# Layer norm sums of the convolution's tiles 0 and 1 by accumulating matmuls, and a third store buffer, in a hybrid recurrence and convolution block

**Profile.** One profiled execution on the slowest core, in us unless ns is written; L12 is line 12 of the kernel. 1 busy time (PEld: TensorE's weight loads), 2 busy tenths in 40 slices (PEclk: granted clock), 3 DMA queues, 4 the chain that ended last, 5 costly groups with the idle time before them and its releaser, 6 DMA issues.

```text
span 2390.4 us, 39922 instructions; the slowest of 8 cores (2376.0 to 2390.4 us)
## 1 busy us (share of the span) xinstructions
PE 2289.6 (96%) x14083; PEld 1138.7 (48%) x14328; DVE 1143.7 (48%) x1836; ACT 974.7 (41%) x1280; POOL 457.5 (19%) x548
## 2 busy tenths in 40 slices
PE   7999999999999988899999999999999999999997
PEld 3555455555555543344444444444444444444443
DVE  4556555555666676534443443533633623621513
ACT  3667677666776764230341241231222223211210
POOL 1111111111100422220320311411411410400301
PEclk8999999999999999999999999999999999999999
DMA  7777899898997568553674664664664663553441
GB/s 222 112 119 122 156 152 147 155 152 155 177 167 230 167 203 279 185 205 137 229 225 144 224 209 151 234 197 161 212 209 156 217 220 135 194 199 145 157 170 66
DMA packets 118947, 424.06 MB, mean 177 GB/s; under 512 B 9936, under 2 KB 42832, under 8 KB 89552
## 3 DMA queue, kind: packets, MB, share of 16 engines
q1 hardware_dynamic: 103168, 370.80, 48.4%
q0 software_dynamic: 15584, 50.70, 16.3%
HBM read 430.20 MB, written 70.58 MB: 209 GB/s over the span
## 4 chain that ended last, share of the span: by engine, by line
PE 84%; ACT 5%; DMA 5%; issue 3%; DVE 2%; POOL 1%; SPq 0%; DVEq 0%; ACTq 0%; POOLq 0%
PE pst L489 83%; DMA ys<-sb_y 4%; ACT L516 1%; ACT sb_F L516 1%; PE pst L501 1%; DVE sb_F L846 1%; DMA sb_W<-w2b 1%; SPq L568 0%; POOL sb_crstd L525 0%; DMA sb_stg<-xt 0%; ACT sb_rs L516 0%; ACT sb_y L546 0%; ACT sb_sg L516 0%; ACT sb_osq L516 0%; DVE sb_R L534 0%
## 5 line engine op out<-in xcount | busy, mean ns | idle before, releaser
L489 PE MATMUL pst<-sb_hT,sb_W 128*128 128x512 bf16 x2761 | 610.4, 380 | 7.6 <-ACT sb_hT L546 4.7
L489 PE MATMUL pst<-sb_xT,sb_W 128*128 128x512 bf16 x2485 | 590.2, 384 | 20.8 <-ACT sb_F L516 4.8
L489 PEld LDWEIGHTS pst<-sb_hT,sb_W 128*128 128x128 bf16 x2816 | 276.2, 98 | 339.1 <-issue 9.2
L516 ACT ACTIVATE sb_q<-pst 128x512 f32<-128x512 f32 x296 | 175.8, 595 | 632.4 <-PE pst L489 621.9
L489 PEld LDWEIGHTS pst<-sb_xT,sb_W 128*128 128x128 bf16 x2560 | 247.5, 99 | 312.7 <-issue 32.4
L489 PE MATMUL pst<-sb_W,sb_xT 128*128 128x256 bf16 (+1 forms) x1995 | 356.8, 328 | 17.6 <-ACT sb_F L516 5.7
L489 PE MATMUL pst<-sb_W,sb_actb 128*128 128x512 bf16 x1380 | 307.0, 379 | 1.5
L525 DVE TENSOR_TENSOR sb_actb<-sb_q,pst 128x512 bf16<-128x512 f32 x176 | 121.0, 687 | 385.9 <-PE pst L489 379.5
L489 PEld LDWEIGHTS pst<-sb_W,sb_xT 128*128 128x128 bf16 x2048 | 197.5, 98 | 141.8 <-issue 26.4
L489 PEld LDWEIGHTS pst<-sb_W,sb_actb 128*128 128x128 bf16 x1408 | 137.2, 98 | 162.8
L534 DVE SCALAR_TENSOR_TENSOR sb_q<-sb_q,pst 128x512 f32<-128x512 f32 x120 | 82.4, 687 | 255.6 <-PE pst L489 255.5
(11 more groups left out here) (103 smaller groups left out, 2168.3 us busy)
## 6 DMA issues: line engine op xcount, KB each, us to landing
sb_W<-w2b SPq DMA_DIRECT2D x208, 1024.0 KB, 6.6
sb_T<-tabb SPq DMA_DIRECT2D x64, 632.0 KB, 9.0
w2b<-w POOLq DMA_DIRECT2D x54, 512.0 KB, 13.9
ys<-sb_y SPq DMA_DIRECT2D x64, 256.0 KB, 8.9
sb_cpre<-ys SPq DMA_DIRECT2D x32, 512.0 KB, 5.9
sb_R<-x SPq DMA_DIRECT2D x8, 2048.0 KB, 10.0
out<-sb_R SPq DMA_DIRECT2D x31, 512.0 KB, 10.1
sb_W<-w2b SPq DMA_DIRECT2D x16, 768.0 KB, 4.5
```

The costliest lines, as they stand in the source:

```text
L489: i = e.matmul(o, lhsT=l, rhs=r, start=s0, stop=s1)
L516: P.add("act", lambda e: e.activation(out=out, in_=in_, func=func, **kw), ks(in_, scale, bias) + list(er), (ks(out) if wkeys is None else ...
```

**Starting point.**

| what | value |
|---|---|
| time, median of 3 executions | 2396.59 us (2393.91 to 2712.07) |
| profiled execution, its own time | 2391.95 us |
| span of its slowest core | 2390.4 us (cores 2376.0 to 2390.4) |
| TensorE (PE) busy | 2289.6 us, 96% of the span |
| VectorE (DVE) busy | 1143.7 us, 48% |
| ScalarE (ACT) busy | 974.7 us, 41% |
| GpSimd (POOL) busy | 457.5 us, 19% |
| chain that ended last | PE 84%, ACT 5%, DMA 5% (stores of the convolution's output 4%), issue 3% |

**Task.**

```python
proj = h @ w_in                                   # (B,S,8192): q, f, i, o_gate, glu_v, glu_g, gate_a, gate_b
# mixer A: gated linear recurrence in chunks of 64 frames, 8 heads, state 128x128
o = hgrn2_recurrence(q, k, v, g)
o = rms_norm(o, hg_norm_g) * silu(o_gate)
y_a = o @ w_hg_out
# mixer B: convolution module
u = glu_v * sigmoid(glu_g)
u = causal_depthwise_conv(u, conv_w, conv_b)      # 31 taps
u = silu(layer_norm(u, conv_ln_g, conv_ln_b))     # over the 1024 channels of a frame
y_b = u @ w_conv_out
mixed = sigmoid(gate_a) * y_a + sigmoid(gate_b) * y_b
h = layer_norm(alpha * h + mixed @ w_out, ln1_g, ln1_b)
ffn = (silu(ffn_g) * ffn_u) @ w_ffn_out           # ffn_g, ffn_u = halves of h @ w_ffn_in, 2816 each
h = layer_norm(alpha * h + ffn, ln2_g, ln2_b)
# S = 4096 frames, D = 1024
```

**Modification.** For tiles 0 and 1, `conv_ln` no longer adds the 8 slices on GpSimd. Each slice is copied with its bias to bfloat16 (on ScalarE or VectorE, as the schedule chooses), its square is written in bfloat16, and 8 + 8 matmuls with a constant of 1/1024 accumulate the two sums in PSUM; before, two matmuls per tile finished them. Tile 0 keeps copies and squares in `un` and `mixed`, tile 1 in four pairs of slices of `hT`. Later tiles stay as they were. The convolution's output gets a third staging buffer. The room for it comes from one padding column less in `u` and a scan mask in bfloat16.

```diff
-UW = 34
+UW = 33
...
-        smask = A.at("smask", take(2048), [128, TS], F32)
+        smask = A.at("smask", take(1024), [128, TS], BF16)
...
-        yo = take(2 * 2048)
-        yst = [A.at(f"y{i}", yo + i * 2048, [128, 4, 128], F32) for i in range(2)]
+        yo = take(3 * 2048)
+        yst = [A.at(f"y{i}", yo + i * 2048, [128, 4, 128], F32) for i in range(3)]
...
+        def shifted(out, in_, bias):
+            fa = lambda e: e.activation(out=out, in_=in_, func=AF.Identity, bias=bias)
+            P.add("act", fa, ks(in_, bias), ks(out), alts={
+                "act": (fa, 0.27 + fsz(out) / 1200.0),
+                "dve": (lambda e: e.tensor_scalar(out=out, in0=in_, scalar1=bias, scalar2=None, op0=ALU.add, op1=ALU.bypass),
+                        0.17 + fsz(out) / 1700.0)})
...
-            ys = yst[G % 2]
+            ys = yst[G % 3]
...
-                dma("sp", dst, ys[r0:r0 + n], f"y{G % 2}_{jj}", wr=[("ys", G, jj)], nbytes=1.0)
+                dma("sp", dst, ys[r0:r0 + n], f"y{G % 3}_{jj}", wr=[("ys", G, jj)], nbytes=1.0)
...
+            if i < 2:
+                if i:
+                    pS1, pS2 = newps(pool), newps(pool)
+                for j in range(8):
+                    xb, sq = (hT[:, 2 * j % 8, :], hT[:, 2 * j % 8 + 1, :]) if i else (un[:, j, :], mixed[:, j, :])
+                    shifted(xb, cpre[:, j, :], cb[:, j:j + 1])
+                    act(sq, cpre[:, j, :], AF.Square, bias=cb[:, j:j + 1])
+                    if i:
+                        mmg([(pS1, ones1024[:], xb, j == 0, j == 7), (pS2, ones1024[:], sq, j == 0, j == 7)])
+                    yield
+                if i == 0:
+                    pS1, pS2 = newps(pool), newps(pool)
+                    mmg([(ps, ones1024[:], src[:, j, :], j == 0, j == 7) for ps, src in ((pS1, un), (pS2, mixed))
+                         for j in range(8)])
+            else:
...
```

More of the change, by code:

```diff
@@ L192, in list_schedule @@
             makespan = max(makespan, fin)
-            op["t"] = t_e
+            op["t"], op["fin"] = t_e, fin
             order.append(i)
@@ L405, in build_nc @@
         on0 = A.at("on0", ro + 24576, [128, 8, TS], BF16)
-        s0 = [A.at(f"s0{i}", ro + 32768 + i * 2048, [128, TS], F32) for i in range(2)]
-        sq0 = [A.at(f"sq{i}", ro + 36864 + i * 2048, [128, TS], F32) for i in range(2)]
         cpre = inU("cpre", [128, 8, TS], F32)
@@ L630, in build_nc @@
         for i in range(2):
-            P.add("dve", lambda e, i=i: e.memset(ub[i][:, :, 0:2, :], 0.0), [],
+            P.add("dve", lambda e, i=i: e.memset(ub[i][:, :, 0:1, :], 0.0), [],
                   [("u", i, "z")] + (ks(stg[3][:]) if i else []), dur=0.9)
@@ L660, in glu_unit @@
                 act(sg[:], ps[:, 256:512], AF.Tanh, scale=0.5)
-                stt(ub[par][:, :, 2 + blk, :], quad(sg[:]), 1.0, quad(ps[:, 0:256]), ALU.add, ALU.mult, wkeys=[("u", par, blk)])
+                stt(ub[par][:, :, 1 + blk, :], quad(sg[:]), 1.0, quad(ps[:, 0:256]), ALU.add, ALU.mult, wkeys=[("u", par, blk)])
                 if blk < 2:
@@ L671, in glu_unit @@
             act(sg[:], ps[:, 256:512], AF.Tanh, scale=0.5)
-            stt(ub[par][:, :, 2 + blk, :], quad(sg[:]), 1.0, quad(ps[:, 0:256]), ALU.add, ALU.mult, wkeys=[("u", par, blk)],
+            stt(ub[par][:, :, 1 + blk, :], quad(sg[:]), 1.0, quad(ps[:, 0:256]), ALU.add, ALU.mult, wkeys=[("u", par, blk)],
                 er=[("u", par, "z")])
@@ L694, in conv_unit @@
                         o = ps[32 * j:32 * j + NBLK, gr * 128:gr * 128 + (30 if tail else 128)]
-                        lh = u[:, cl // 4, (1 if tail else 2):(1 if tail else 2) + NBLK, cl % 4]
+                        lh = u[:, cl // 4, (0 if tail else 1):(0 if tail else 1) + NBLK, cl % 4]
                         rh = T[:, ti + 128:ti + 158] if tail else T[:, ti:ti + 128]
@@ L937, in conv_ln @@
         def conv_ln(i):
[L938 to L948, removed]
@@ L949, in conv_ln @@
-            b1, b2 = scb
-            ts_(b1[:], S1[:], pp[:, 44:45], None, ALU.add, ALU.bypass)
-            cp(b2[:], S2[:])
-            pool = "a" if i else "c"
-            pS1, pS2 = newps(pool), newps(pool)
-            mmg([(pS1, ones1024[:], b1[:], True, True)])
-            mmg([(pS2, ones1024[:], b2[:], True, True)])
+            sc = scr2 if i else scr2[:4]
+            pool = "a" if i else "c"
+            if i < 2:
[13 more added lines that the diff above has]
+            else:
+                S1, S2 = cmean, crstd
+                prev = None
+                for j in range(8):
+                    sq = rot("scr2", sc)
+                    act(sq[:], cpre[:, j, :], AF.Square, bias=cb[:, j:j + 1])
+                    if j:
+                        tt_(S1[:], cpre[:, 0, :] if j == 1 else S1[:], cpre[:, j, :], ALU.add, eng="pool")
+                        tt_(S2[:], prev[:] if j == 1 else S2[:], sq[:], ALU.add, eng="pool")
+                    prev = sq
+                    yield
+                b1, b2 = scb
+                ts_(b1[:], S1[:], pp[:, 44:45], None, ALU.add, ALU.bypass)
+                cp(b2[:], S2[:])
+                pS1, pS2 = newps(pool), newps(pool)
+                mmg([(pS1, ones1024[:], b1[:], True, True)])
+                mmg([(pS2, ones1024[:], b2[:], True, True)])
```

**Outcome.** Faster: a run takes 0.82% less time than it did.

With the change the kernel took 2374.5, 2376.0 and 2378.6 us. The ratio to the kernel before is 0.9918 (95% interval 0.9895 to 0.9940), that is 14 to 25 us, about 20 us, faster.

The account below looks back on a forecast made before the run. TensorE was taken to bound the kernel nearly everywhere, busy 96% of the span. Layer norms about even (5.8 us back, 6.0 paid) and 9 us from the store buffer took 2396.6 to 2388 us, range 2372 to 2402.

Parts of the forecast that it names:

- the layer norms: Sums of tiles 0 and 1, moved from GpSimd to matmuls: 5.8 us back, 6.0 us paid, so about even.
- the store buffer: Third buffer for the convolution's output: removes 22.9 us of ScalarE's store waits, of which about 9 us reach TensorE.
- TensorE's three gaps of 1.33, 1.95 and 5.07 us: TensorE's idle around tile 1's second sum, until 966.81 us: first two gone, half of the third, 5.8 us back.
- The price: TensorE gets 16 matmuls for each of two tiles instead of 4 in all: 28 more at 0.215 us, 6.0 us.
- 40% of ScalarE's 22.9 us of waiting for stores: Projections' evictions stand behind the stalled one in ScalarE's in-order queue, so about 9 us of its store waits reach TensorE.
- The way it could have ended slower: Stores' waits hidden under TensorE's queue, added matmuls paid in full (6.0 us), copies delaying last recurrence steps: 2405 us.

**Why the prediction was right, and where its terms were off.**

The forecast was 2388 us, 9 us faster than 2396.6; it came out about 20 us faster, in the forecast direction and inside its range of 2372 to 2402. But the sum came near by luck: the layer norms, put at nothing, by themselves gave 14 us on the slowest core and the whole gain in the mean over the cores, and the store buffer, put at 9 us, added nothing to that mean.

- **The main cause of the measured outcome** is the convolution's layer norm of tile 1 at the hand-over between the stages. Before, GpSimd's additions did harm twice: they ended late (940.2 us, while the out-projection had begun at 928.3), so TensorE idled while the merge of tile 1 waited, and the first of them ran beside VectorE's last steps of the recurrence and slowed these. From the last store of the convolution's output to the first feed-forward matmul the change takes the mean of the cores from 212.7 to 196.8 us, 15.9 of its 16.2 us. It is shown by a kernel that leaves both parts of the change out and only gives tile 1's squares their own buffers and holds GpSimd's additions until the recurrence is done: 192.5 us for that stretch, and a ratio of 0.9907 where the change has 0.9918. The own buffers alone shortened the second half of the stretch, from the out-projection on, from 86.0 to 75.3 us; holding the additions shortened the first half, up to the out-projection, from 126.3 to 117.3.
- **Layer norms: forecast even (5.8 us back, 6.0 us paid).** This is the term that failed by size: with the matmul sums alone, the store buffers left at two, the ratio was 0.9942, 14 us, and the mean span over cores 18.6 us shorter (2388.1 to 2369.5). The mechanism for the second half was right: TensorE's three gaps of 1.33, 1.95 and 5.07 us were to shrink by 5.8, and shrank by 7.7 to one of 0.67. What was not counted at all was the stretch ahead of the out-projection: with the matmul sums alone it became 8.4 us shorter (126.7 to 118.3), TensorE's waits there fell from 13.3 to 5.9 us, 4.4 of that for `K`, which VectorE makes in the recurrence, and its granted clock rose from 0.944 to 0.990. In the whole change, where the third buffer reorders this stretch again, the wait for `K` is still 3.6 us for 5.0; there a shorter wait for the merge's weights, 2.2 us, counts for more, and the clock rose to 0.978. The rows of TensorE that the sum used began at 905 us and could not show it. The trace of before did: TensorE waited 4.36 us for `K` while GpSimd added.

```profile
868.78 1.01 PE L501 MATMUL pst<-sb_identB,sb_K 128*128 128x128 bf16 x8 [4.36 <-DVE sb_K L525]
```

- **The price was about right where it can be read.** 28 matmuls at 0.215 us were put on TensorE's path in full, 6.0 us. Where tile 1's sums are matmuls, the part from the out-projection to the feed-forward took 77.8 and 78.0 us, where GpSimd makes them early 75.2 and 75.3: 2.6 us, near the 3.0 us of tile 1's 14 extra matmuls. The price of tile 0's matmuls is not shown apart: the stretch ahead of the out-projection is 118.3 us with them and 117.3 us with all sums on GpSimd and out of the way, but the first has 4.4 us more of busy TensorE (112.1 for 107.7) and 2.5 us less of waits.
- **Store buffer: forecast 9 us, nothing on top of the layer norms.** Two steps failed. The first was that 40% of ScalarE's 22.9 us of waiting for stores reaches TensorE. With the third buffer added alone to the kernel before, ScalarE's waits for stores did vanish, but TensorE's waits up to the last store fell by only 2.7 us (38.4 to 35.7, mean of the cores): waits for the projections' evictions shrank, and waits for the loads of the tap tables grew by 5.4 us. The second was to add the two terms as if each stood by itself. In mean span over cores the buffer alone gave 9.6 us (2388.1 to 2378.5, ratio 0.9947), the matmul sums alone 18.6, both together 18.4 (2369.7), and added to the kernel with held additions the buffer cost 7 us. So the 9 us of the forecast were met in size by the buffer alone, but not by its path, since fewer waits are 1.8 of the 5.6 us that it gained up to the out-projection; the rest is the same matmuls at a higher granted clock. An effect that changes its sign with what it is combined with points to the order that the list schedule finds; this was not tried apart.
- **The way it could have ended slower**, 2405 us, needed the copies to delay the last recurrence steps. They did not: with the copies and squares on ScalarE and VectorE and none of tile 1's additions on GpSimd, the stretch ahead of the out-projection became shorter.

What stays open: why TensorE's wait for the merge's weights fell from 3.23 to 0.76 us on core 6 (it varies between the kernels, 1.6 us in one and 4.9 in three pieces in another), by what path the third buffer gains when it comes alone, and whether it narrows the spread between cores: with held additions the slowest core lay 8.1 us above the mean with two buffers and 7.9 with three.

**What to carry to other kernels.**

Before a slow engine's work is moved to the bottleneck engine, ask what made it late: here the additions were fast enough, but began behind scratch that another stage held to its end, and ran beside a neighbour that they slowed. A few lines that change buffers and order gave as much as 28 matmuls. Where a schedule is found by a program, a freed buffer reorders everything; take a part's effect from events on all cores (last store, first matmul of the next stage), not from the waits that it was meant to remove, and see that the same work lies ahead of the mark in both kernels. Two parts that are each worth something alone need not add up: here 18.6 and 9.6 us made 18.4.

**What the runs showed of the hardware.**

VectorE's operations with two operands in SBUF took longer by most of a GpSimd addition when the two ran side by side. With tile 1's additions beside them the 128x256 bfloat16 multiply took 1.40 and 1.48 us, and 0.42 with the additions held; the 128x1024 one took 2.29 and 1.22 us. GpSimd's addition took up to 2.19 us where it met such operations and 1.26 us at the least (its timeline in the kernel before):

```profile
856.92 2.19 POOL L525 TENSOR_TENSOR sb_cmean<-sb_cpre 128x512 f32<-128x512 f32 x1 [29.61 <-DVE sb_q L534]
859.06 2.39 POOL L554 COPY sb_E<-sb_F 128x8 f32<-128x8 f32 x3
861.41 1.26 POOL L525 TENSOR_TENSOR sb_cmean<-sb_cmean,sb_cpre 128x512 f32<-128x512 f32 x1
```

The Trainium skill, in "SBUF — State Buffer", section "SBUF: two separate sides", says that VectorE and GpSimd lock a shared pair of ports for a whole instruction and that the other one waits, for VectorE operations with two SBUF inputs too. VectorE's extra 0.98 to 1.07 us, just under one addition of 1.26 us, agree with it.

The wait also cost clock. The windows of 850 to 910 us, with own buffers alone and then with the additions held as well (PE, PEld, DVE, ACT, POOL busy, then the granted clock of TensorE, DMA share, GB/s):

```profile
850.00:910.00 60.00, 48.38 (x306) 26.77 (x304) 44.07 (x61) 40.94 (x50) 25.10 (x24) 0.91 0.68 231
```

```profile
850.00:910.00 60.00, 53.06 (x341) 28.11 (x340) 45.04 (x65) 41.03 (x51) 27.36 (x25) 1.00 0.87 283
```

After the gap of 6.48 us for `K`, from 862.8 to 869.3 us, TensorE spent part of the stretch at 1.2 instead of 2.4 GHz (0.60 in 870 to 875 us, 0.91 over the whole window), and 306 recorded matmuls fit into the 60 us; with the gap at 1.26 us the clock stayed at 1.00, and 341 fit.
